# Smaller weight conversions over other stages, and the block indicators loaded late, in a hybrid attention layer

## What was changed

The eight conversions of 64 x 2048 elements become sixteen of 64 x 1024. They are issued in stages 2 to 5 instead of 3 to 6, four in each: one where one stood before, one after the first and one after the fifth k projection of the stage, and one after the store of q. The two indicator loads move from stage 2 to stage 6. The wait before the load of `w1` counts eight conversions instead of four.

```diff
         for kv, (W1, ld, freed) in enumerate(((W1K, ld_w1k, a_vs.at(31)), (W1V, ld_w1v, a_fm.at((7, 16))))):
-            e.wait_ge(*st_w1[kv].at(3))
+            e.wait_ge(*st_w1[kv].at(7))
...
         def w1_job(n):
-            kv, lq = n // 4, n % 4
-            cs = slice(lq * 2048, lq * 2048 + 2048)
+            kv, lq = n // 8, n % 8
+            cs = slice(lq * 1024, lq * 1024 + 1024)
...
-            if 3 <= stl < 7:
-                w1_job(2 * stl - 6)
-            if stl == 2:
+            if 2 <= stl < 6:
+                w1_job(4 * stl - 8)
+                e.wait_ge(*a_fm.at((stl, 0)))
+                w1_job(4 * stl - 7)
+                e.wait_ge(*a_fm.at((stl, 4)))
+                w1_job(4 * stl - 6)
+            if stl == 6:
                 e.dma_start(out=KS0[64:128, :], in_=D["ind"][:, :]).then_inc(*ld_ind.up(0, 16))
                 e.dma_start(out=KS1[0:64, :], in_=D["ind"][:, :]).then_inc(*ld_ind.up(1, 16))
...
-            if 3 <= stl < 7:
-                w1_job(2 * stl - 5)
+            if 2 <= stl < 6:
+                w1_job(4 * stl - 5)
```

## The computation

```python
h = rms_norm(x, g_attn[l])
z = h @ w_in[l]
...
def compress_blocks(kv, pe, w1, w2):     # w1: 2048 x 256, for k and for v
    ...
    return jax.nn.silu(blk @ w1) @ w2
```

## The kernel as it stood

| | before |
|---|---|
| median of 3 runs | 1677.47 us (1671.28 to 1682.83) |
| the profiled execution | 1692.55 us, span 1691.0 us on core 4 |
| cores 0 to 3, median span, granted clock | 1669.6 us, 0.972 |
| cores 4 to 7, median span, granted clock | 1687.1 us, 0.956 |
| TensorE busy, share of the span | 90% |
| DMA software queue, share of 16 engines | 15.6% |
| DMA hardware queue q1, share of 16 engines | 32.1% |

### One profiled run, no edit

The page is one execution under the profiler, slowest core; times in us unless marked ns, Lnnn a source line. Parts: engine busy times, 40 slices in busy tenths (PEclk is TensorE's granted clock), DMA queues, the critical chain, the costliest instruction groups (busy, mean ns, idle before and its releaser), DMA issues.

```text
span 1691.0 us, 38752 instructions; the slowest of 8 cores (1656.8 to 1691.0 us)
## 1 busy us (share of the span) xinstructions
PE 1518.2 (90%) x13777; PEld 846.8 (50%) x13928; DVE 705.7 (42%) x1597; ACT 928.1 (55%) x1279; POOL 153.3 (9%) x219
## 2 busy tenths in 40 slices
PE   6999999878788788888787899999999999999997
PEld 2566656645555454555455544444444444444443
DVE  2333333456667564745555422323412421530412
ACT  5354444489999999999898943422311310420411
POOL 4001111000000000000000012221100100000000
PEclk9999999889999999999998999999999999999999
DMA  9544455545445444553626682102472572563543
GB/s 188 134 114 120 131 117 118 135 62 78 85 66 86 72 79 78 83 89 54 96 47 89 168 253 74 50 26 75 130 233 71 178 231 80 170 204 100 159 153 112
DMA packets 201086, 193.93 MB, mean 115 GB/s; under 512 B 113601, under 2 KB 167674, under 8 KB 198724
## 3 DMA queue, kind: packets, MB, share of 16 engines
q1 hardware_dynamic: 184496, 146.10, 32.1%
q0 software_dynamic: 16176, 45.12, 15.6%
q10 hardware_dynamic: 228, 0.22, 0.1%
HBM read 192.05 MB, written 50.63 MB: 144 GB/s over the span
## 4 chain that ended last, share of the span: by engine, by line
PE 64%; ACT 20%; issue 7%; DMA 4%; DVE 2%; POOL 1%; SPq 1%; ACTq 0%; DVEq 0%; POOLq 0%
PE pair L1045 63%; ACT arena L965 18%; DMA arena<-wkv 2%; DMA arena<-xf 2%; ACT arena L1041 1%; PE pair L1054 1%; ACT arena L1035 1%; ACT arena L976 1%; POOL arena L822 0%; PE pair L1317 0%; DVE arena L1559 0%; SPq L656 0%; ACTq L964 0%; DMA arena<-arena 0%; POOL arena L818 0%
## 5 line engine op out<-in xcount | busy, mean ns | idle before, releaser
L1045 PE MATMUL pair<-arena 128*128 128x65 bf16 (+9 forms) x13381 | 1500.1, 272 | 152.5 <-ACT arena L965 85.2
L1045 PEld LDWEIGHTS pair<-arena 128*128 128x128 bf16 (+3 forms) x13532 | 822.3, 99 | 809.9 <-issue 345.1
L965 ACT ACTIVATE arena<-pair 128x1024 bf16<-128x1024 f32 x620 | 592.4, 1036 | 48.0 <-PE pair L1045 45.9
L997 ACT ACTIVATE arena<-pair 128x512 f32<-128x512 f32 x128 | 76.2, 597 | 339.7 <-PE pair L1045 337.2
L1749 DVE SCALAR_TENSOR_TENSOR arena<-pair,arena 128x512 bf16<-128x512 f32 x128 | 88.2, 691 | 136.6 <-ACT arena L997 136.6
L1559 DVE TENSOR_TENSOR arena<-arena 128x528 bf16<-128x528 bf16 x272 | 105.2, 426 | 2.7 <-PE pair L1045 2.0
L1712 DVE TENSOR_TENSOR arena<-pair,arena 128x512 f32<-128x512 f32 x32 | 20.5, 686 | 199.4 <-PE pair L1045 199.4
L985 ACT ACTIVATE arena<-pair 128x512 f32<-128x512 f32 x32 | 19.1, 597 | 93.4 <-PE pair L1045 93.3
L1732 DVE TENSOR_TENSOR arena<-pair,arena 128x512 f32<-128x512 f32 x32 | 22.1, 691 | 114.4 <-PE pair L1045 114.4
L865 POOL DMA_DIRECT2D wf_bf<-wf x64 | 31.1, 486 | 399.4 <-ACT arena L965 396.6
L1621 DVE TENSOR_REDUCE arena<-arena 128x4 f32<-128x508 f32 (+15 forms) x32 | 22.7, 710 | 83.6 <-ACT arena L976 81.0
(11 more groups left out here) (137 smaller groups left out, 646.3 us busy)
## 6 DMA issues: line engine op xcount, KB each, us to landing
arena<-wf_bf SPq DMA_DIRECT2D x256, 128.0 KB, 3.1
arena<-wf_bf SPq DMA_DIRECT2D x128, 256.0 KB, 4.1
arena<-xf SPq DMA_DIRECT2D x32, 512.0 KB, 4.5
wf_bf<-wf POOLq DMA_DIRECT2D x64, 256.0 KB, 4.8
arena<-xo SPq DMA_DIRECT2D x16, 512.0 KB, 4.6
out<-arena SPq DMA_DIRECT2D x15, 512.0 KB, 5.5
h_own<-arena POOLq DMA_DIRECT2D x8, 512.0 KB, 6.2
q_own<-arena POOLq DMA_DIRECT2D x8, 512.0 KB, 3.0
```

The source lines that it names most:

```text
L965: e.activation(Pts[n % 9], scores(u)[:, :], AF.Exp, scale=SCALE).then_inc(*e_ex.up(u))
L997: e.activation(sqr[n % 2], up_bank(stl, ffc)[:, 0:512], AF.Square).then_inc(*g_sq.up(n))
L1045: return e.matmul(o, lhsT, rhs, start=first, stop=last, skip_group_check=True)
```

## Expected

TensorE's projections were taken to set the pace in the touched stages. Terms: 0 to -1 us for stages 4 and 5, +1 us for stage 6, nothing for stage 2; sum 0 to +1 us, forecast 1677.5 us, range 1669 to 1687.

## Measured

Change in run time: +0.66%.

| | before | after |
|---|---|---|
| median of all runs | 1682.83 us (9 runs, 1671.28 lowest) | 1692.57 us (9 runs, 1689.04 lowest) |
| ratio of the two | | 1.0066, 95% interval 1.0035 to 1.0096 |
| end of attention, mean over the cores | 987.0 us | 1004.5 us |

The kernel became 0.66% slower, some 11 us. The ratios, and the two-execution figures of some experiments, use only executions in which neither die ran at a lowered clock; the profiled execution before is not one of them, but from 800 to 980 us its granted clock was 0.91 to 0.93 on all eight cores. The row "end of attention" is the start of the first sigmoid of the gate stage in the two profiled executions; it is 17.5 us later, so the loss lies ahead of the last 40% of the kernel. The profiled execution after has a span of 1691.0 us on core 6.

A forecast was written before the change was run, and what follows sets the result against it.

The forecast's parts named there:

- The place: Stages touched by the change: conversions and indicator loads reach the end only through x loads sharing the DMA engines; no size.
- no gain was in sight: Whole kernel: the competitor of the x loads isn't removed, bias copies stay in stages 3 to 6; sum 0 to +1 us.
- +1 us for the indicators in the seventh stage: Stage 6, counted from 0: two indicator loads, 10.3 us each, replace two half-size conversions of some 10 us; +1 us.
- over 7 us of slack: Stage 6: the x load only shares engines with the indicators and has over 7 us of slack, so large exposure is unlikely.
- The other side named in the prediction: Stage 6: indicators behind the bias rows expose their whole 20.6 us, kernel about 1698 us; held unlikely, slower by over 1%: 0.04.
- 0 to -1 us for the two stages before it: Stages 4 and 5: one piece plus a second of the same total size before the x load, a third soon after; 0 to -1 us.
- the late x loads on cores 4 to 7: Stages 3 to 5 before the change: late x loads cost some 3 us on the disturbed cores, nothing on the others.

## Afterwards

### Why the prediction was wrong

The main cause of the slowdown is that the loads of x in the fifth to seventh of the eight stages land later, since the moved transfers (the first three of each stage's four small conversion pieces, and the indicators) now run beside the load and beside the copies of bias rows ahead of it. ScalarE's idle time for x rose from 2.8 to 16.5 us, mean of the eight cores, and the kernel from 1682.83 to 1692.57 us (ratio 1.0066, 1.0035 to 1.0096). With all of them issued behind the stage's store of q, the waits were zero on all cores and the kernel took 1675.96 us beside 1680.39 us.

- **The place was right.** The prediction said that nobody waits for the conversions or the indicators themselves, and that they reach the end only through the x loads with which they share the DMA engines. So it was: the kernel in which no x load came late lost nothing.
- **Right too: no gain was in sight.** A late x load cost the kernel before only 0 to 3.2 us in a stage, and the bias copies stay. Even the kernel without any wait for x was only 0.19% faster (interval 0.9959 to 1.0003).
- **The step that failed first: +1 us for the indicators in the seventh stage.** The prediction let two 10.3 us loads take the place of two conversions of half the size, granted the x load over 7 us of slack and called a large exposure unlikely. The wait went from 1.1 to 8.2 us. Only one of those two conversions stood ahead of the x load, as the other was issued behind the store of q, so two transfers of 512 KB took the place of one of 256 KB. The 10.3 us had been measured in a stage without bias copies; beside them the indicators took 18.4 us, and the x load behind them 14.1 to 18.2 us, where it took 9.1 us before (core 4) and the fastest x loads 3.3 to 3.6 us. With the indicators put back alone the ratio to the kernel before fell from 1.0066 to 1.003; with them moved and the conversions left large, at their two places but a stage earlier, it was 1.0043. The other side named in the prediction, that they show in this stage, is what happened, at about a third of the 20.6 us it gave.
- **The second: 0 to -1 us for the two stages before it.** The prediction counted the same bytes ahead of the x load and took the third of a stage's four pieces as harmless since it comes after. The waits there rose from 0.9 and 0.8 to 4.5 and 3.8 us. With the third piece behind the store of q they were 0.7 and 0.9 us; with the indicators put back as well, the kernel was at 1.0005 of the one before, while with the indicators put back and the third piece in place it was at 1.003 (the intervals, 0.998 to 1.003 and 1.0005 to 1.0056, overlap).
- **Under both lies one error: the slack was already spent.** The prediction granted the x load over 7 us of slack and priced each transfer by a median landing time from elsewhere. ScalarE was ready for the load 7.6 us after its issue (a landing time of 12.29 us less a wait of 4.65 us on core 0 after the change, and the same difference in the next two stages). On core 4 the load took 8.6 to 9.3 us in the kernel before, so there every further microsecond counted in full, in three stages.
- **A misreading beside it.** The prediction counted the late x loads on cores 4 to 7 of the profile before and nothing on the others. In that same profile the longest waits were on cores 2 and 3, 5.9 and 8.2 us over the three stages.
- **No cost of the smaller pieces as such was found.** With each large conversion split into two halves at the old places the ratio was 1.0007 (0.9987 to 1.0028), so at most 0.28%. Whether their size matters together with their new places stays open.
- **Some of the loss came on top of the waits.** After the longest wait, 10 us without work on TensorE on core 6, the granted clock was 0.50 (1.2 GHz) for about 5 us of the work that followed, and a projection part that takes 3.88 us in other stages took 6.06. The end of attention came 17.5 us later for 13.7 us of waits; on cores 0 to 3 it was 12.7 for 12.3 us and on cores 4 to 7 22.3 for 15.0, so the clock's share over all cores isn't shown. The ratio of the kernel's times comes to only 11 us; where the rest is given back stays open.

Why the x load is so sensitive, two observations tell. On core 6 of the changed kernel a late load was outstanding from 183.63 to 194.60 us, and from 189 to 191 us the 16 DMA engines were 0.20 busy, which is the work of some three engines. That fits a load that waits for a few busy engines while the others are free. And with the two loops of the bias copies exchanged, so that 128 rows and not 2 heads are outermost, the waits fell from 16.5 to 3.9 us with all of the change in place, and two executions took 1676.93 and 1680.08 us. The Trainium skill, "DMA: Bandwidth & Descriptors", section "Why a DMA increments its semaphore by 16 and not by 1", states that a transfer runs on the largest number of engines up to 16 that divides the slowest dimensions of both sides, which for an outer dimension of 2 is two engines. By that rule the trace agrees in kind: a share near 0.2 before the exchange and 276 instead of 143 GB/s after it. The profile doesn't tell which engine works, so the number two itself isn't shown here. In the seventh stage the few engines are not the whole story: while the indicators and the late x load ran there (254 to 262 us, core 6), all engines were 0.95 to 1.04 busy, and 3.4 of the 8.2 us of wait stayed with the loops exchanged.

What stays open: in the kernel before, its second large conversion issued at the moment of the third piece, twice that piece's size, gave waits of only 2.0, 0.2 and 0 us. So neither bytes nor the moment of issue alone says how late x will be. The two small pieces in front seem to be needed as well, and the order in which single engines meet the packets may be the reason, but no run shows it. The waits of the fifth and sixth stages also vary between executions of the same code there: 8.3 us in sum in the changed kernel and 6.1 us with the indicators put back.

### What to carry to other kernels

Before moving a transfer that nobody waits for, look at what else is in flight where it goes, and read the slack of the one load that somebody waits for there: its landing time on every core against the moment when it is needed. If some core already waits for it, that slack is zero. A landing time measured in another stage is no price: the indicators' 10.3 us became 18.4 us. A low DMA share while a load is outstanding, 0.20 here, can mean that the load waits for a few engines; look then for a transfer in front with a small outermost dimension, and exchange its loops before moving anything else.

### What was not expected of the hardware

- A load of 512 KB that lands in 3.3 to 3.6 us at best took up to 18.2 us beside GpSimd's transfers, five times as long, while the engines were mostly idle towards its end (0.15 to 0.27 busy). The Trainium skill, "DMA: Bandwidth & Descriptors", section "Queues, rings and completion order", states that each engine takes turns between its queues packet by packet; an estimate from this, with two queues and turns of equal length, is a factor of two, which the trace exceeds.
- A bias copy of 192 KB landed in 17.4 us and one of 384 KB, issued just before it on the same queue, in 5.9 us. With the loops exchanged they took 9.8 and 7.7 us (medians of core 0).
- Conversions of 128 KB (`w1v`) landed in 5.1 us when issued behind the store of q and the two 512 KB indicators in 9.3 us; with three of four pieces and the indicators beside the bias copies it was 9.0 and 18.3 us (medians of core 0).
- After 10 us without work TensorE's granted clock stood at half for about 5 us of the work that followed, and a projection part took 6.06 instead of 3.88 us.
